# Hybrid attention layer: block selection split between index sums, front pieces moved, and the gate path's SiLU from tanh with a product on VectorE

### What does this kernel compute?

```python
g = sigmoid(gate_logits)                                  # 3 gates per head of group A
o_nsa = g[...,0:1]*o_cmp + g[...,1:2]*o_sel + g[...,2:3]*o_win
o_nsa = o_nsa.reshape(B, S, 512) * silu(z_n)
# o_sel: 16 blocks of 64 keys, chosen per query from the sums of the compressed branch's
# probabilities (imp = p_cmp . overlap; first, current and previous block forced)
# o_dsa: 256 keys per query, the largest of score = sum_h relu(qi_h . ki) * wi_h
o_dsa = o_dsa.reshape(B, S, 512) * silu(z_d)
return x + concatenate([o_nsa, o_dsa]) @ w_out
```

### Which lines change?

- The Silu of ScalarE becomes z(1 + tanh(z/2)): ScalarE writes the tanh into `zt`, which shares its memory with the norm's two buffers, and VectorE (`gate_z`) multiplies by z in PSUM. The factor of 2 goes into the gates and into the ones column of the dsa values. The two banks are now held until VectorE's product.
- `select` is cut in five parts. From tile 5 on they stand between the index sums of the next tile's chunks instead of ahead of them, and the index pieces begin up to three steps earlier.
- From tile 5 on the front and output pieces end with the sel steps; the block mask's transpose and GpSimd's mixing come later.
- The first reduction of `bracket` reads pairs of elements.

```diff
+MIX_APART = 5
...
     nxt_ = i_ + 1 < NQ
-    put(d0 - 1 if i_ == 0 else d0 + max(0, min(7, n_ - 3)), "nsT", i_, 0, 1)
+    apart_ = i_ >= MIX_APART and nxt_
+    if not apart_:
+        put(d0 - 1 if i_ == 0 else d0 + max(0, min(7, n_ - 3)), "nsT", i_, 0, 1)
     at_ = d0
     if nxt_:
+        lead_ = 3 if i_ > MIX_APART else 0
         for k_ in range(2 * nchunks(i_ + 1)):
-            at_ = min(d0 + k_, last_)
+            at_ = min(d0 - lead_ + k_, last_)
             put(at_, "idx", i_ + 1, k_ // 2, k_ % 2)
-    at_ = min(max(at_, s0 - 4), last_)
-    end_ = END["win", i_ + 1] - 2 if nxt_ else END["sel", i_] - 2
+    if not apart_:
+        at_ = max(at_, s0 - 4)
+    at_ = min(at_, last_)
+    end_ = END["win", i_ + 1] - 2 if nxt_ and not apart_ else END["sel", i_] - 2
     first_, second_ = [], []
     if nxt_:
         first_ += [("qT", i_ + 1, w, 1) for w in range(2)]
-    if i_ >= 1:
-        second_.append(("mxT", i_ - 1, 0, 1))
+    if apart_:
+        first_.append(("nsT", i_, 0, 1))
     if i_ + 2 < NQ:
         a_, b_ = front_pieces(i_ + 2)
+        if i_ >= MIX_APART:
+            b_.insert(4, ("mxT", i_ - 1, 0, 1))
+        elif i_ >= 1:
+            a_.insert(0, ("mxT", i_ - 1, 0, 1))
         second_ += a_ + b_ + [("qiT", i_ + 2, 0, 1)]
+    elif i_ >= 1:
+        second_.append(("mxT", i_ - 1, 0, 1))
     if i_ >= 1:
         second_ += [("out", i_ - 1, h, half) for h in range(2) for half in range(2)]
...
-        xn_b = sbuf(es, "xnb", [128, 1024], BF16)
-        hT_b = sbuf(es, "hTb", [128, 8, 128], BF16)
+
+        xh = sbuf(es, "xhb", [128, 2048], BF16)
+        xn_b = xh[:, 0:1024]
+        hT_b = xh[:, 1024:2048].rearrange("p (a b) -> p a b", b=128)
+        zt = xh[:].bitcast(F32).rearrange("p (a b) -> p a b", b=512)
...
                     if before[0] == "out":
                         e.wait_ge(v_out, 2 * before[1] + before[2] + 1)
+                    elif before[0] == "z":
+                        e.wait_ge(v_z, before[1] + 1)
...
                 if j >= 1:
                     e.wait_ge(p_F, JOB["xT", j - 1, 0] + 1)
-                act(xn_b[:], xt[:], AF.Square, accum_out=st_b[:, 0:1]).then_inc(a_x2, 1)
+                    e.wait_ge(v_z, j)
+                act(xn_b, xt[:], AF.Square, accum_out=st_b[:, 0:1]).then_inc(a_x2, 1)
...
                 if kind == "z":
-                    if j >= 3:
-                        e.wait_ge(g_mix, j - 2)
-                    act(Zs[j % 3][:].rearrange("p (a b) -> p a b", b=512), FF[:], AF.Silu).then_inc(a_F, 1)
+                    act(zt, FF[:], AF.Tanh, scale=0.5).then_inc(a_F, 1)
...
-                    if (kind, j, w, half) == ("q", 0, 1, 1):
+                    if (kind, j, w, half) == ("z", 0, 1, 1):
                         x_front(1)
...
+            def gate_z(j):
+
+                e.wait_ge(a_F, READ["z", j, 0])
+                if j >= 3:
+                    e.wait_ge(g_mix, j - 2)
+                stt(Zs[j % 3][:].rearrange("p (a b) -> p a b", b=512), zt, 1.0, FF[:], ALU.add, ALU.mult).then_inc(v_z, 1)
...
                 g = G[j % 3]
                 e.wait_ge(a_F, READ["qi", j, 0])
-                ts(g[:], g[:], 1.0, None, ALU.add).then_inc(v_ord, done.tick())
+                ts(g[:], g[:], 1.0, 2.0, ALU.add, ALU.mult).then_inc(v_ord, done.tick())
...
+            def index_scores(j, ch):
+
+                w = min(512, nkeys(j) - ch * 512)
+                scs = SC[:, ch * 512:ch * 512 + w]
...
+            def mask_scores(j):
...
-                e.tensor_reduce(out=gm, in_=SC[:, 0:nkeys(j)].rearrange("p (k m) -> p m k", m=256), axis=AX.X,
-                                op=ALU.max).then_inc(v_ord, done.tick())
+                blocks = nkeys(j) // 256
+                if blocks == 2:
+                    e.tensor_reduce(out=gm, in_=SC[:, 0:512].rearrange("p (k m) -> p m k", m=256), axis=AX.X,
+                                    op=ALU.max).then_inc(v_ord, done.tick())
+                else:
+                    pairs = blocks // 2 * 512
+                    e.tensor_reduce(out=gm, in_=SC[:, 0:pairs].rearrange("p (u m c) -> p m u c", m=256, c=2), axis=AX.XY,
+                                    op=ALU.max).then_inc(v_ord, done.tick())
+                    if blocks % 2:
+                        e.wait_ge(v_ord, done.n)
+                        tt(gm, gm, SC[:, pairs:pairs + 256], ALU.max).then_inc(v_ord, done.tick())
...
-            def select(i):
+            def select(i, part):
...
+                if part == 0:
...
+                elif part == 1:
+                    e.wait_ge(v_ord, done.n)
+                    tt(oc, oc, sm[:, 8:16].unsqueeze(2).to_broadcast([128, 8, 64]), ALU.mult).then_inc(v_ord, done.tick())
+                elif part == 2:
+                    e.wait_ge(v_ord, done.n)
+                    red(imp[:], oc.rearrange("p (g r) j -> p g j r", g=2)).then_inc(v_ord, done.tick())
...
+                elif part == 3:
+                    e.wait_ge(v_ord, done.n)
+                    for g in range(2):
+                        e.max(out=m8[:, g, 0:8], in_=imp[:, g, :]).then_inc(v_ord, done.tick())
...
+                else:
+                    for g in range(2):
+                        e.wait_ge(v_ord, done.n - 1)
+                        e.max(out=m8[:, g, 8:16], in_=oc[:, g, :]).then_inc(v_ord, done.tick())
...
+            gate_z(1)
             for i in range(NQ):
                 if i >= 2:
                     residual(i - 2)
-                if i >= 1:
-                    global_factors(i - 1)
-                select(i)
-                local_factors(i)
+                between = i >= MIX_APART and i + 1 < NQ
+                if not between:
+                    if i >= 1:
+                        global_factors(i - 1)
+                    for part in range(5):
+                        select(i, part)
+                    local_factors(i)
                 if i + 1 < NQ:
-                    index_scores(i + 1)
+                    chunks = nchunks(i + 1)
+                    for ch in range(chunks):
+                        index_scores(i + 1, ch)
+                        if between:
+                            if ch == 0:
+                                global_factors(i - 1)
+                            for part in range(5):
+                                if part * (chunks - 1) // 6 == ch:
+                                    select(i, part)
+                            if 5 * (chunks - 1) // 6 == ch:
+                                local_factors(i)
+                    mask_scores(i + 1)
                     bracket(i + 1)
                     for it in range(NIT):
                         search_pass(i + 1, it)
                         if i + 2 < NQ and it == 5:
                             gates(i + 2)
+                        if i + 2 < NQ and it == 8 and between:
+                            gate_z(i + 2)
                     mask_keys(i + 1)
+                    if i + 2 < NQ and not between:
+                        gate_z(i + 2)
...
+            e.memset(Vaug[:, :, 0:2, :, 64:65], 1.0)
+            e.memset(Vaug[:, :, 2:3, :, 64:65], 2.0).then_inc(g_init, 1)
...
-                e.wait_ge(a_F, READ["z", i, 0])
+                e.wait_ge(v_z, i + 1)
...
+                apart = i >= MIX_APART and i + 1 < NQ
+                if apart:
+                    if i + 2 < NQ:
+                        x_norm(i + 2)
+                    e.wait_ge(v_S, 2 * (i + 1))
                 if i >= 1:
                     mix_global(i - 1)
                 mix_local(i)
                 if i + 2 < NQ:
-                    x_norm(i + 2)
+                    if not apart:
+                        x_norm(i + 2)
                     index_query(i + 2)
```

More of the change, by code:

```diff
@@ L328, in build @@
             big = junk8[:].bitcast(F32)
-            impn = SC[:, 0:512].rearrange("p (h j) -> p h j", j=64)
-            imp2 = SC[:, 512:640].rearrange("p (g j) -> p g j", j=64)
             gm, gm2 = big[:, 512:768], big[:, 768:1024]
@@ L421, in build @@
         g_mix = sem("g_mix")
+        v_z = sem("v_z")
         N_CONST = 4 * 16
@@ L987, in read_out_job @@
                 if kind == "xT":
-                    act(hT_b[:], T, AF.Copy).then_inc(a_F, 1)
+                    act(hT_b, T, AF.Copy).then_inc(a_F, 1)
                 elif kind == "qi":
@@ L1030, in evict @@
                         e.wait_ge(g_A, i)
+                        if kind == "cmp":
+                            e.wait_ge(v_nsel, 2 * i)
                     elif i >= 2 or kind == "sel":
@@ L1198, in _ @@
                 cast(n)
+            gate_z(0)
             compressed_keys()
@@ L1205, in gates @@
                 e.wait_ge(a_F, READ["qi", j, 0])
-                ts(g[:], g[:], 1.0, None, ALU.add).then_inc(v_ord, done.tick())
+                ts(g[:], g[:], 1.0, 2.0, ALU.add, ALU.mult).then_inc(v_ord, done.tick())
                 e.wait_ge(v_ord, done.n)
                 e.reciprocal(out=g[:], in_=g[:]).then_inc(v_G, 1)
-            def index_scores(j):
```

(79 more changed lines are left out.)

### What does the profiler show before the change?

One profiled execution on the slowest core, in us unless ns is written; L12 is line 12 of the kernel. 1 busy time (PEld: TensorE's weight loads), 2 busy tenths in 40 slices (PEclk: granted clock), 3 DMA queues, 4 the chain that ended last, 5 costly groups with the idle time before them and its releaser, 6 DMA issues.

```text
span 1664.5 us, 36377 instructions; the slowest of 8 cores (1648.1 to 1664.5 us)
## 1 busy us (share of the span) xinstructions
PE 1287.7 (77%) x11124; PEld 633.3 (38%) x11124; DVE 1214.9 (73%) x1911; ACT 1104.8 (66%) x1411; POOL 750.7 (45%) x854
## 2 busy tenths in 40 slices
PE   2676777777687878788878787878878878889796
PEld 1444444433233333343333333433334334344342
DVE  3777775168878888887979797887968879879400
ACT  2555553455566767777676867778677787787664
POOL 2568854777875574553535353250531514300201
PEclk9989986766798898888988999998889999898878
DMA  7576655100100100101010101000010000000001
GB/s 216 146 167 158 168 133 158 49 17 18 43 30 15 43 30 14 43 3 42 3 41 3 42 2 43 2 31 14 3 42 2 30 2 2 29 2 2 26 1 39
DMA packets 37607, 77.08 MB, mean 46 GB/s; under 512 B 6832, under 2 KB 16048, under 8 KB 37168
## 3 DMA queue, kind: packets, MB, share of 16 engines
q1 hardware_dynamic: 37424, 74.75, 16.0%
HBM read 66.34 MB, written 8.39 MB: 45 GB/s over the span
## 4 chain that ended last, share of the span: by engine, by line
PE 38%; DVE 22%; ACT 15%; issue 14%; POOL 6%; DMA 3%; DVEq 1%; SPq 0%; ACTq 0%; POOLq 0%
PE p_pp L602 19%; PE p_ff L602 11%; ACT s_ET L878 8%; PE p_oo L602 7%; DVE s_junk L1257 6%; DVE s_SC L1082 4%; ACT s_junk L878 2%; POOL s_ktmp2a L1390 2%; DVE s_kbufa L1074 2%; DVE s_krota L1074 2%; POOL s_ktmpb L1411 1%; DMA s_xta<-x_all 1%; DMA s_wst<-wO 1%; DVE s_ktmpa L1074 1%; PE p_ff L605 1%
## 5 line engine op out<-in xcount | busy, mean ns | idle before, releaser
L878 ACT ACTIVATE s_ET<-p_pp 128x1024 bf16<-128x1024 f32 x644 | 649.9, 1024 | 142.4 <-PE p_oo L602 139.4
L1257 DVE TENSOR_SCALAR_CACHE_REDUCE s_junk<-s_SC,s_thr 128x512 uint8<-128x512 f32 (+14 forms) x165 | 429.9, 2605 | 19.9 <-DVE s_thr L1082 1.0
L602 PEld LDWEIGHTS p_oo<-s_Vaug,s_ET 128*128 128x128 bf16 x4960 | 235.0, 103 | 184.9 <-issue 123.1
L602 PE MATMUL p_oo<-s_Vaug,s_ET 128*128 128x65 bf16 x4960 | 278.3, 202 | 8.1 <-ACT s_OcmpA L878 5.9
L1082 DVE SCALAR_TENSOR_TENSOR s_SC<-s_junk,s_wi,s_SC 128x512 f32<-128x512 bf16 (+1 forms) x213 | 191.3, 898 | 71.8 <-ACT s_junk L878 54.0
L602 PE MATMUL p_pp<-s_QnT,s_KT 64*128 64x512 bf16 x696 | 147.3, 417 | 76.2 <-ACT s_ET L878 71.9
L878 ACT ACTIVATE s_junk<-p_ff 128x1024 bf16<-128x1024 f32 (+1 forms) x142 | 139.5, 982 | 77.9 <-DVE s_SC L1082 45.2
L602 PE MATMUL p_pp<-s_i,s_negd 128*128 128x512 bf16 x544 | 185.4, 426 | 0.0
L602 PE MATMUL p_ff<-s_wQb,s_hTb 128*128 128x512 bf16 (+1 forms) x640 | 162.9, 393 | 11.3 <-ACT s_hTb L878 9.3
L1389 POOL TENSOR_TENSOR s_ktmp2b<-s_kqi,s_csb 128x128 f32<-128x128 f32 x15 | 6.8, 456 | 356.9 <-ACT s_wi L878 354.8
L602 PE MATMUL p_pp<-s_QdT,s_KT 64*128 64x512 bf16 x544 | 118.3, 425 | 63.6 <-ACT s_ET L878 48.6
(11 more groups left out here) (177 smaller groups left out, 2142.3 us busy)
## 6 DMA issues: line engine op xcount, KB each, us to landing
s_xta<-x_all SPq DMA_DIRECT2D x32, 512.0 KB, 6.2
s_wst<-wQ SPq DMA_DIRECT2D x32, 291.5 KB, 5.6
s_wst<-w SPq DMA_DIRECT2D x32, 256.0 KB, 5.0
s_xt<-x_own SPq DMA_DIRECT2D x16, 512.0 KB, 3.5
s_xr<-x_own SPq DMA_DIRECT2D x16, 512.0 KB, 3.6
y<-s_xr SPq DMA_DIRECT2D x16, 512.0 KB, 2.7
s_wst<-wO SPq DMA_DIRECT2D x16, 256.0 KB, 4.0
s_csa<-cs_all SPq DMA_DIRECT2D x32, 64.0 KB, 2.1
```

Source lines behind the costliest of these rows:

```text
L602: return e.matmul(out, lhsT=lhsT, rhs=rhs, start=start, stop=stop, skip_group_check=True)
L878: return e.activation(out=out, in_=in_, func=func, **kw)
L1257: e.tensor_scalar(out=junk8[:, 0:n], in0=SC[:, 0:n], scalar1=thr[:, 0:1], scalar2=None, op0=ALU.is_ge, op1=ALU.add, accum_out=thr[:, 1:2]) ...
```

### How long did it take before?

| what | value |
|---|---|
| time, median of 3 (lowest to highest) | 1662.05 us (1660.73 to 1678.23) |
| the profiled execution's own time | 1665.86 us |
| its span on the slowest core | 1664.5 us |
| TensorE matmul busy | 1287.7 us, 77% |
| VectorE busy | 1214.9 us, 73% |
| ScalarE busy | 1104.8 us, 66% |
| GpSimd busy | 750.7 us, 45% |
| granted TensorE clock, mean of the slowest core | 0.872 |
| chain that ended last | TensorE 38%, VectorE 22%, ScalarE 15%, issue 14%, GpSimd 6% |

### What was predicted before the run?

TensorE and ScalarE were taken to bound the kernel together where the change acts. Terms of -25, -13, -2 and +10 us summed to -30 us, giving 1632 us, range 1606 to 1657.

### Faster or slower?

Run time went up by 3.7%.

The changed kernel takes 1725.52 us (median of 4 runs, 1725.35 to 1726.9), the kernel before beside it 1661.39 us. The ratio is 1.0366, with a 95% interval of 1.0297 to 1.0435: 64 us slower.

The account below looks back on a forecast made before the run.

Parts of the forecast that it names:

- +10 us: VectorE's 16 added products, about 1.4 us each, TensorE's possible waits for the banks, and win steps losing their filling: +10 us.
- the table loads: ScalarE around reads of z: 30 of 39 loads go, 38 us of ScalarE, two thirds counted as time: -25 us.
- strongest other way: Product behind VectorE's counting passes: TensorE waits 4 us per tile, +56 us, 1678 us; slower by over 1%: 0.08.
- the search rarely ends last: VectorE's threshold search: dsa steps waited only 11.9 us in all for its mask.
- a fuller TensorE at a lower clock: TensorE, when fuller, may be granted a clock below this run's 0.872; left in the range, with no term.
- the ring: Index scores: ScalarE stood 45.2 us for VectorE's sums; selection is only one cause, so a third counted: -13 us.
- the earlier mask: VectorE's mask for dsa steps, coming earlier, brings at most a part of the 11.9 us waited: -2 us.
- predicted total of -30 us: Whole kernel: sum of all the predicted gains and costs, giving 1632 us; faster by over 1% had chance 0.69.

Follow-up runs that it names:

- too early: The changed kernel with VectorE's product of z after an earlier counting pass, the third to the seventh by tile, also in tiles 1 to 4: 1666.96 us, ratio 1.0031.

### Why was the prediction wrong?

**The outcome.** The kernel became 64 us slower, because TensorE had to wait for the two PSUM banks of z (the gate projection) until VectorE, in the middle of the counting passes of its threshold search, came to the product: 133.5 us in 13 waits. With ScalarE's Silu put back and all else left as changed, the kernel took 1630.3 us instead of 1725.5 us. With the tanh and the product kept, and the product only put, tile by tile, behind the counting pass during which z gets ready (fitting passes, below), it took 1630.9 us.

**The step that failed.** The prediction gave "+10 us" to VectorE's 16 products, TensorE's waits for the banks and the emptier win steps together. Without the product, and with all else of the change in place, the kernel took 1610.3 us, so the product and its waits alone cost 115 us (1725.5 - 1610.3). The other terms came out at -20 us for the table loads and -29 us for the rest, and with them the sum is +66 us, against the 64 us measured. The prediction named the mechanism as its strongest other way, but at 4 us per tile, with 0.08 as the whole chance of slower by over 1%; the trace had 10.3 us per wait.

The trace of before gives part of that price. In tile 9 ScalarE's read of z ends at 993.96 us and the ninth counting pass, behind which the product was to stand, ends at 996.83 us, 2.9 us later. ScalarE's line and VectorE's are

```profile
992.94 1.02 ACT L878 ACTIVATE s_Zs<-p_ff 128x1024 bf16<-128x1024 f32 x1
```

```profile
993.68 3.15 DVE L1257 TENSOR_SCALAR_CACHE_REDUCE s_junk<-s_SC,s_thr 128x2816 uint8<-128x2816 f32 x1
```

In tiles 5 to 13 the ninth pass ends 2.0 to 4.4 us behind the read, in tiles 1 to 4 the mask 3.9 to 10.7 us behind it. With 0.6 us of small instructions between pass and product, and 1.2 us for the product, the banks would by these instants be held an estimated 76 us longer in the 13 tiles: more than the 56 us of the other way, and far less than the 133.5 us of waits measured.

Most of the rest came from the change itself, which moved the read of z against the passes: from tile 5 on the pieces of work that make z end with the steps of the selected-block branch (sel), and no longer with those of the window branch (win) behind them. With Silu back and everything else as changed, the same two instructions of tile 9 are

```profile
968.72 1.02 ACT L895 ACTIVATE s_Zs<-p_ff 128x1024 bf16<-128x1024 f32 x1
```

```profile
975.94 3.15 DVE L1288 TENSOR_SCALAR_CACHE_REDUCE s_junk<-s_SC,s_thr 128x2816 uint8<-128x2816 f32 x1
```

Here the ninth pass ends 9.4 us behind the read, and 7.8 us on average over tiles 5 to 13. With the pieces and the selection as before as well, and only the pairwise reduction changed, it ends 0.3 us ahead of it on average. So the place after the ninth pass, which nearly fits the old layout, comes some 8 us late in the new one, and the prediction priced the two parts of the change apart. The old layout with the product behind the ninth pass was not run. With the old layout and the product behind the mask in every tile, the waits were up to 16.8 us and 175.0 us in all, and the kernel took 1783.0 us.

**Why slack on VectorE did not absorb it.** The prediction's remark that the search rarely ends last was right of the kernel before: dsa scores waited 11.9 us for masks. It does not mean that an engine with slack at the end of a tile can serve a short request in its middle. The product takes 1.22 us; the passes ahead of it in the same in-order queue are what TensorE waited for. Nor was the lost time won back: TensorE, held up, delivered its output products later, and VectorE stood idle for them 153.6 us, against 98.8 us with Silu back and 99.3 us with the product at fitting passes. VectorE's other long wait, for the first index scores, was 107.3 us in the changed kernel, but already 88.0 us with Silu back and 16.7 us with the old layout and Silu: most of it comes with the moved pieces and selection. TensorE waited for VectorE in the middle of a tile, and VectorE for TensorE around its ends.

**The clock was low after the waits.** The stretch before one of the 13 waits of the changed kernel (9.07 us long), the wait, the 5.3 us after it, and the next. Each row has the stretch and its length, busy us and count of PE, PEld, DVE, ACT and POOL, then the granted TensorE clock, the DMA share and GB/s:

```profile
1025.00:1036.00 11.00, 9.82 (x96) 4.29 (x94) 10.13 (x14) 6.95 (x7) 8.21 (x13) 0.94 0.02 7
1036.00:1045.10 9.10, 0.09 (x4) 0.00 (x0) 8.44 (x10) 0.00 (x0) 0.00 (x0) 0.53 0.01 2
1045.10:1050.40 5.30, 5.18 (x30) 1.91 (x30) 4.96 (x5) 3.35 (x4) 0.00 (x0) 0.52 0.00 0
1050.40:1055.00 4.60, 4.60 (x45) 1.97 (x44) 3.97 (x7) 2.59 (x3) 0.00 (x0) 1.00 0.02 5
```

TensorE comes out of the idle stretch at 0.52, close to the 1.2 GHz level, with 30 matmuls in 5.3 us, and has 45 in 4.6 us once the clock is back at 2.4 GHz. How much of the 64 us the low clock made was not measured. The prediction feared the opposite, a fuller TensorE at a lower clock. The runs do not bear that out: the cores had 0.872 to 0.893 in the profiled run of the kernel before, and 0.905 to 0.920 in those with Silu back and with the product at fitting passes, which do the same matmuls in a shorter span. The Trainium skill ("TensorE: Matmul & The Clock Gate", "HAM oscillation — how this bites in real kernels") says the same of the direction, that idle gaps bring the slow clock and a piece after them starts cold; this trace agrees, with 0.52 after 9.07 us of idle.

**The table loads: right mechanism, size near.** The prediction took 38 us of ScalarE's loads away and counted 25 us of it. Tanh between Exps needed no load (39 loads became 9), and with tanh in place of Silu and no product the gain was 20.0 us (1630.3 to 1610.3 us), while TensorE's waits for the Exp fell from 131.4 to 108.9 us. The Trainium skill ("ScalarE: Activation LUTs", "Table sets") lists exp and tanh in one set, and this trace agrees. Its section on what a load costs gives 1283 ns and a further 1380 ns of drain per switch; in the kernel before a load takes 1.28 us, the read of z starts 0.02 us behind it, and the next load 0.02 us behind the read, so no such drain is seen here.

**The gain of the gate path is used up by its product.** At fitting passes the kernel took 1630.9 us (four runs, 1620.3 to 1635.5), no different from the 1630.3 us with Silu; so the banks' holding time, the product, and what else hangs on it cost about the 20 us that the table loads gave (1630.9 - 1610.3), give or take the spread of these runs. How those 20 us divide was not tried; 27.3 us of bank waits were still there.

**The index ring and the selection: right, under-sized.** The prediction counted -13 us for the ring and -2 us for the earlier mask. The pairwise reduction alone brought 9 us, which the prediction had no term for, and the selection between the sums with the moved pieces and the later mixing another 20 us; how these divide was not tried. ScalarE's wait for the sums fell from 45.2 to 20.2 us with Silu back, but was still 39.5 us with the pairwise reduction alone. VectorE's index sums also took 23 us less (191.3 to 168.3 us), which the prediction did not count either. The sum without the gate path, -29 us, happens to be the predicted total of -30 us, for other reasons.

### What carries over to other kernels?

When a buffer's release is handed from one engine to another, its price is not the length of the new instruction but the time from when the data are ready to when the new engine's order comes to it; read both instants from the trace of before, tile by tile, and then shift them by what the change itself moves: here its other part put the data some 8 us earlier against that order. Put a short instruction that others wait for directly behind the long pass during which its data get ready, not behind a fixed number of passes, and check that it doesn't then wait itself: too early cost 36 us here (1667.0 against 1630.9 us), too late 95 us. An engine that idles at the end of a tile is no proof that it can answer in the middle of one.

### What did the runs show of the hardware?

- A maximum over 4096 elements per partition into 256 took 7.2 us when each result's inputs stood 256 elements apart, and 4.4 us when they were read as adjacent pairs with the same count of elements. The Trainium skill ("SBUF — State Buffer", in "Door 1: The DMA port swizzle", the note on cachelines) says that two hits on each 16-byte line are needed for full speed; the two durations agree with it. The line of the kernel before and that of the changed one:

```profile
1481.85 7.22 DVE L1235 TENSOR_REDUCE s_junk<-s_SC 128x256 f32<-128x4096 f32 x1
```

```profile
1545.71 4.42 DVE L1272 TENSOR_REDUCE s_junk<-s_SC 128x256 f32<-128x4096 f32 x1
```

- VectorE's index sums have a mean of 785 ns after and 898 ns before, for the same 213 instructions. In the kernel before three of them took 4.38 us where GpSimd mixed the outputs beside them, against 2.46 us a few microseconds later (VectorE's timeline of the kernel before):

```profile
1447.80 4.38 DVE L1082 SCALAR_TENSOR_TENSOR s_SC<-s_junk,s_wi,s_SC 128x512 f32<-128x512 bf16 x3
...
1452.68 2.46 DVE L1082 SCALAR_TENSOR_TENSOR s_SC<-s_junk,s_wi,s_SC 128x512 f32<-128x512 bf16 x3
```

GpSimd's timeline beside it:

```profile
1448.55 1.49 POOL L1411 TENSOR_TENSOR s_OwinA<-s_OwinA,s_cfA 128x512 f32<-128x512 f32 x1
1450.18 1.44 POOL L1411 TENSOR_TENSOR s_cA<-s_cA,s_OwinA 128x512 f32<-128x512 f32 x1
```

With mixing held back until the sums are done, from tile 5 on, all five kernels have 785 to 795 ns; with the old layout, 894 to 907 ns. The Trainium skill ("SBUF — State Buffer", "SBUF: two separate sides") tells of a port pair that VectorE and GpSimd take in turns, which would do this; no run here changed the mixing alone.
